# Block compression of an attention layer: its first matrix product with blocks as weights on column halves, and two transposes behind it

## What was changed

The 62 block columns of a step are padded with two zero columns to 64 and become the weights. Keys use columns 0 to 63 of the array and values columns 64 to 127, so each writes its own half of the partitions of one PSUM bank; the 256 columns of first-layer weights are the moving operand. Keys and values take turns step by step, VectorE announces the blocks after every fourth step, and both ring buffers are released at one value of the semaphore. The result has the blocks on the partitions, so that after the gelu it is transposed twice (128x128 each) and copied from PSUM before the second layer.

```diff
@@ -1095,13 +1095,14 @@
     with ExitStack() as stack:
         def sb(name, shape):
             return stack.enter_context(nc.sbuf_tensor(name, shape, F32))
-        blocks = sb("cmp_blocks", [P, 2, 16, N2])
-        x = sb("cmp_x", [P, 4 * N2])
-        t = sb("cmp_t", [P, 4 * N2])
+        blocks = sb("cmp_blocks", [P, 2, 16, HD])
+        x = sb("cmp_x", [P, 2 * P])
+        t = sb("cmp_t", [P, 2 * P])
+        xT = sb("cmp_x_turned", [P, 2, P])
         root = sb("cmp_root", [P, N2])
         sq = sb("cmp_sq", [P, N2])
         for kv in range(2):
-            core.used_up[core.plan[f"cmp{kv}"][0]] = (f["products_done"], f["products_done"].value(kv + 1))
+            core.used_up[core.plan[f"cmp{kv}"][0]] = (f["products_done"], f["products_done"].value(1))
         with nc.Block("compress") as block:
             @block.sync
             def _(sp):
@@ -1110,22 +1111,27 @@
             @block.vector
             def _(dve):
                 dve.wait_ge(f["misc_loaded"].sem, f["misc_loaded"].value(128))
-                for kv in range(2):
-                    for m in range(16):
+                dve.memset(blocks[:, :, :, N2:HD], 0.0)
+                for m in range(16):
+                    for kv in range(2):
                         last = dve.tensor_scalar(
-                            blocks[:, kv, m, :].rearrange("p (g c) -> p g c", g=2),
+                            blocks[:, kv, m, 0:N2].rearrange("p (g c) -> p g c", g=2),
                             shifted[:, kv, :, 2 * m:2 * m + 16 * (NC_CMP - 1) + 1:16],
                             core.param("cmp_pos", 16 * kv + m, 1), None, ALU.add)
-                    last.then_inc(f["made"].sem, 1)
-
-                dve.wait_ge(f["products_done"].sem, f["products_done"].value(2))
-                core.v_chain(dve, dve.tensor_copy(x[:, :], core.bank(0, P, 4 * N2)))
+                    if m % 4 == 3:
+                        last.then_inc(f["made"].sem, 1)
+
+                dve.wait_ge(f["products_done"].sem, f["products_done"].value(1))
+                core.v_chain(dve, dve.tensor_copy(x[:, :], core.bank(0, P, 2 * P)))
                 core.v_chain(dve, dve.tensor_tensor(t[:, :], x[:, :], x[:, :], ALU.mult))
                 core.v_chain(dve, dve.tensor_scalar(t[:, :], t[:, :], 0.044715, 1.0, ALU.mult, ALU.add))
                 dve.tensor_tensor(t[:, :], t[:, :], x[:, :], ALU.mult).then_inc(f["squared"].sem, 1)
                 dve.wait_ge(f["exped"].sem, f["exped"].value(1))
                 core.v_chain(dve, dve.tensor_scalar(t[:, :], t[:, :], 1.0, 0.5, ALU.add, ALU.mult))
                 dve.tensor_tensor(x[:, :], t[:, :], x[:, :], ALU.mult).then_inc(f["made"].sem, 1)
+                dve.wait_ge(f["turned"].sem, f["turned"].value(1))
+                dve.tensor_copy(xT[:, :, :].rearrange("p h c -> p (h c)"), core.bank(4, P, 2 * P))\
+                    .then_inc(f["copied"].sem, 1)
                 dve.wait_ge(f["summed"].sem, f["summed"].value(1))
                 dve.tensor_copy(VC[:, :], core.bank(2, NC_CMP, P))
                 dve.wait_ge(f["rooted"].sem, f["rooted"].value(1))
@@ -1138,20 +1144,26 @@
 
             @block.tensor
             def _(pe):
-                for kv in range(2):
-                    c, w = core.chunk(f"cmp{kv}")
+                chunks = [core.chunk(f"cmp{kv}") for kv in range(2)]
+                for c, _ in chunks:
                     core.await_chunk(pe, c)
-                    pe.wait_ge(f["made"].sem, f["made"].value(kv + 1))
-                    for ht in range(2):
-                        last = products(pe, core.bank(0, P, N2, (2 * kv + ht) * N2),
-                                        [(w[:, m, ht * P:(ht + 1) * P], blocks[:, kv, m, :]) for m in range(16)])
-                    last.then_inc(f["products_done"].sem, 1)
-                pe.wait_ge(f["made"].sem, f["made"].value(3))
-                products(pe, core.bank(1, P, N2), [(w2[:, 0, ht, :], x[:, ht * N2:(ht + 1) * N2]) for ht in range(2)])
+                for m in range(16):
+                    if m % 4 == 0:
+                        pe.wait_ge(f["made"].sem, f["made"].value(m // 4 + 1))
+                    for kv, (_, w) in enumerate(chunks):
+                        last = pe.matmul(core.psum[HD * kv:HD * kv + HD, 0, 0:2 * P], blocks[:, kv, m, :],
+                                         w[:, m, 0:2 * P], start=m == 0, stop=m == 15)
+                last.then_inc(f["products_done"].sem, 1)
+                pe.wait_ge(f["made"].sem, f["made"].value(5))
+                for ht in range(2):
+                    last = pe.transpose(core.bank(4, P, P, ht * P), x[:, ht * P:(ht + 1) * P], core.const("ident"))
+                last.then_inc(f["turned"].sem, 1)
+                pe.wait_ge(f["copied"].sem, f["copied"].value(1))
+                products(pe, core.bank(1, P, N2), [(w2[:, 0, ht, :], xT[:, ht, 0:N2]) for ht in range(2)])
                 for g in range(2):
                     last = products(pe, core.bank(2, NC_CMP, HD, g * HD),
-                                    [(x[:, (2 + ht) * N2 + g * NC_CMP:(2 + ht) * N2 + (g + 1) * NC_CMP],
-                                      w2[:, 1, ht, 0:HD]) for ht in range(2)])
+                                    [(xT[:, ht, HD + g * NC_CMP:HD + (g + 1) * NC_CMP], w2[:, 1, ht, 0:HD])
+                                     for ht in range(2)])
                 last.then_inc(f["summed"].sem, 1)
                 pe.wait_ge(f["normed"].sem, f["normed"].value(1))
                 pe.matmul(core.bank(3, P, N2), core.const("blocks"), sq[:, :], start=True, stop=True)\
@@ -1166,15 +1178,15 @@
                 core.functions(act, LOG_EXP)
                 act.wait_ge(f["summed"].sem, f["summed"].value(1))
                 act.activation(sq[:, :], core.bank(1, P, N2), ACT.Square).then_inc(f["normed"].sem, 1)
-                act.wait_ge(f["turned"].sem, f["turned"].value(1))
+                act.wait_ge(f["turned"].sem, f["turned"].value(2))
                 core.s_chain(act, act.activation(root[:, :], core.bank(3, P, N2), ACT.Ln, bias=core.eps[:, 0:1],
                                                  scale=1.0 / HD))
                 act.activation(root[:, :], root[:, :], ACT.Exp, scale=-0.5).then_inc(f["rooted"].sem, 1)
     core.consumed += 2
     f["misc_loaded"].advance(128)
-    f["made"].advance(3)
-    f["products_done"].advance(2)
-    for k in ("squared", "exped", "summed", "rooted", "silued", "normed", "turned"):
+    f["made"].advance(5)
+    f["turned"].advance(2)
+    for k in ("products_done", "copied", "squared", "exped", "summed", "rooted", "silued", "normed"):
         f[k].advance(1)
```

## What the kernel has to compute

```python
def compress_blocks(t, pos, w1, w2):
    B, S, G, D = t.shape
    nc = (S - CMP_BLOCK) // CMP_STRIDE + 1
    idx = jnp.arange(nc)[:, None] * CMP_STRIDE + jnp.arange(CMP_BLOCK)[None, :]
    blocks = t[:, idx] + pos[None, None, :, None, :]
    flat = blocks.transpose(0, 1, 3, 2, 4).reshape(B, nc, G, CMP_BLOCK * D)
    return jax.nn.gelu(flat @ w1) @ w2
...
        kc = rms_norm(compress_blocks(ckv[:, :, 0], cmp_pos[layer, 0], cmp_w1[layer, 0], cmp_w2[layer, 0]), gains[5])
        vc = compress_blocks(ckv[:, :, 1], cmp_pos[layer, 1], cmp_w1[layer, 1], cmp_w2[layer, 1])
```

## Where the time went without the edit

| | |
|---|---|
| time, median of 3 runs | 2888.23 us (2880.66 to 2930.06) |
| the profiled execution's own time | 2882.36 us |
| span of the profiled execution | 2880.6 us |
| mean granted clock of TensorE over the span | 0.945 |
| TensorE matmul busy | 2617.0 us (91%) |
| TensorE weight load busy | 1363.2 us (47%) |
| VectorE busy | 977.1 us (34%) |
| ScalarE busy | 657.8 us (23%) |
| GpSimd busy | 222.9 us (8%) |
| mean memory traffic | 118 GB/s |

### Profiler output for the unedited kernel

The page is one execution under the profiler, slowest core; times in us unless marked ns, Lnnn a source line. Parts: engine busy times, 40 slices in busy tenths (PEclk is TensorE's granted clock), DMA queues, the critical chain, the costliest instruction groups (busy, mean ns, idle before and its releaser), DMA issues. The chain is left out here.

```text
span 2880.6 us, 27576 instructions
## 1 busy us (share of the span) xinstructions
PE 2617.0 (91%) x9684; PEld 1363.2 (47%) x9685; DVE 977.1 (34%) x2218; ACT 657.8 (23%) x1399; POOL 222.9 (8%) x361
## 2 busy tenths in 40 slices
PE   7998888999999999998789998699996979969996
PEld 3446554444434333344455464444444457534443
DVE  1101654011166756721351832412113146231112
ACT  2210565000010110003261311311112327321111
POOL 0000121000100010000010001100001012110001
PEclk9996799999999999999899999899998989979997
DMA  4623000112225435521000011579513100059933
GB/s 173 169 88 124 23 30 1 59 58 88 88 109 208 180 121 221 213 106 67 1 1 1 0 62 71 208 291 366 200 73 119 44 1 2 1 200 338 373 116 124
DMA packets 50817, 339.53 MB, mean 118 GB/s; under 512 B 6752, under 2 KB 9632, under 8 KB 33298
## 3 DMA queue, kind: packets, MB, share of 16 engines
q1 hardware_dynamic: 32370, 274.40, 25.4%
q0 software_dynamic: 10848, 36.81, 3.5%
q10 hardware_dynamic: 7488, 26.84, 2.3%
HBM read 296.77 MB, written 40.21 MB: 117 GB/s over the span
## 5 line engine op out<-in xcount | busy, mean ns | idle before, releaser
L189 PE MATMUL banks<-H,ring 128*128 128x512 f32 (+3 forms) x1840 | 765.7, 574 | 31.7 <-ACT H L230 17.8
L189 PEld LDWEIGHTS banks<-H,ring 128*128 128x128 f32 (+1 forms) x1840 | 351.1, 192 | 438.4 <-issue 424.5
L189 PE MATMUL banks<-gate_up_w,H 128*128 x800 | 355.6, 598 | 0.0
L189 PEld LDWEIGHTS banks<-gate_up_w,H 128*128 128x128 f32 x800 | 150.0, 193 | 169.7 <-issue 169.6
L189 PE MATMUL banks<-hidden,ring 128*128 128x512 f32 x512 | 221.8, 594 | 1.6 <-PEq L358 1.6
L189 PE MATMUL banks<-down_w,hid_t 128*128 x400 | 180.0, 593 | 2.0 <-DVE hid_t L2285 2.0
L189 PEld LDWEIGHTS banks<-hidden,ring 128*128 128x128 f32 x512 | 96.8, 190 | 126.0 <-issue 126.0
L2278 DVE TENSOR_TENSOR hid<-silu_a,banks 128x256 f32<-128x256 f32 x50 | 21.1, 421 | 331.1 <-ACT silu_a L2347 232.2
L189 PE MATMUL banks<-ring,H 128*128 128x128 f32 (+3 forms) x480 | 121.4, 416 | 2.6 <-PEq L535 2.6
L423 DVE SCALAR_TENSOR_TENSOR mlp_down_scaled<-ring,silu_c,mlp_down_scaled 128x512 f32<-128x512 f32 x168 | 121.6, 766 | 3.0
L189 PEld LDWEIGHTS banks<-down_w,hid_t 128*128 128x128 f32 x400 | 76.0, 190 | 97.0 <-issue 97.0
(11 more groups left out here) (389 smaller groups left out, 3044.2 us busy)
## 6 DMA issues: line engine op xcount, KB each, us to landing
ring<-in_weights SPq DMA_DIRECT2D x70, 2048.0 KB, 10.1
gate_up_w<-in_experts SPq DMA_DIRECT2D x32, 2048.0 KB
down_w<-in_experts SPq DMA_DIRECT2D x32, 1024.0 KB, 7.4
y_rows<-H ACTq DMA_DIRECT2D x50, 512.0 KB, 7.0
bias_tables<-bias_table SPq DMA_DIRECT2D x1, 6400.0 KB
h_rows<-down_w SPq DMA_DIRECT2D x10, 512.0 KB, 3.0
bias_tiles<-bias_tables SPq DMA_DIRECT2D x12, 256.0 KB, 2.9
X<-in_xT SPq DMA_DIRECT2D x4, 512.0 KB, 6.7
```

The costliest lines, as they stand in the source:

```text
L189: last = pe.matmul(out, lhsT, rhs, start=n == 0, stop=n == len(pairs) - 1)
```

## Forecast, written ahead of the run

TensorE works alone around the change, limited by weight loads. Matmuls -12.4, earlier start -1, transposes and copy +1.5, bias tiles +3.5 sum to -8.4 us; from executions of 2881 to 2888 us, 2876 us is predicted, range 2863 to 2890.

## Measured

Run time went down by 0.82%.

The changed kernel takes 2861.34 us, the median of 5 runs (2856.3 to 2868.1). With two more runs beside the three above, the kernel before takes 2887.5 us (median of 5, 2880.66 to 2930.06). The ratio is 0.9918, with a 95% interval of 0.9894 to 0.9942; on 2882 us that is 24 us, between 17 and 31. In the two profiled executions the span falls from 2880.6 to 2855.5 us, by 25.1 us.

What follows compares the result with a forecast made beforehand.

Steps and rivals of the forecast that it cites:

- the chances: Whole kernel: faster by over 2% 0.01, within 2% 0.97, slower 0.02.
- the term of the first layer's matmuls: Compression's first layer: 64 instructions at 134 ns, 8.6 us at higher clock, 17.1 at lower; 15 us taken, 12.4 us saved.
- the charge for the bias tiles: Before the attention: both ring slots released at once, so bias tiles queue behind 4 MB; 3.5 us charged.
- What bounded the layer before: Compression's first layer: weight loads limit TensorE at clock 0.50, 128 instructions in 27.4 us, 214 ns each.
- The strongest other way: First layer: halves run one after the other at the lower clock, 28.9 us; kernel ends 5 us later, at 2893 us.
- The earlier start: First layer: starting after a quarter of VectorE's blocks gives 1 us more.
- Transposes and copy: Before the second layer: two transposes, a copy of 0.42 us and handoffs come onto the path, about 1.5 us.
- merely shifted: Attention after the compression: it starts after the changed part, so the summed -8.4 us should reach the end.

## Afterwards

### Why the prediction was right in direction and too small in size

The forecast was a gain of 8.4 us, 2876 us with a range of 2863 to 2890. Measured are 2861.34 us, just under the range, and a gain of 24 us (17 to 31). The direction was right, and the time lies within 2% as the chances had it (0.97); the size was about a third, because the term of the first layer's matmuls was 5.1 us too small, the charge for the bias tiles 2.7 us too large, and one effect, 3.6 us in the attention stage that follows, was not in the sum.

**Main cause.** The first layer of the compression takes 10.0 us instead of 27.5. Two things do this, each shown by a run. First, 256 moving columns per matmul, where 62 went, go with a rise of TensorE's clock from 1.2 to 2.4 GHz in the middle of the layer; the layer before ran 27.5 us at 1.2 GHz. With the old orientation and only the moving columns doubled by repeating them, the clock rose after 3.2 us and the layer took 16.1 us. Second, the column halves work side by side. With all keys multiplied first and then all values, so that neighbours share a half, the layer took 15.6 us, one matmul every 0.427 us at the low clock, where the changed kernel does two in that time. So the swap without the overlap is worth 27.5 - 15.6 = 11.9 us, about as much as the clock alone in the old orientation (11.4 us), and the overlap takes another 5.6 us. These shares depend on the order: had the clock stayed low, the overlap would be worth nearly all of the gain, as 64 instructions one after the other would take 27.3 us and 32 pairs 13.7 us (an estimate from the pace of 0.427 us).

**What bounded the layer before.** The prediction said weight loads, at 214 ns each. That held: with twice the moving columns the pace at the low clock was still 3.2 us for 15 instructions, 0.21 us each, and 12.87 us for 115 at the higher clock, 0.11 us each. Nor was it a fixed cost of an instruction. In the second layer of the kernel before, also at the low clock, matmuls with about as many moving columns (64) but weight tiles of only 31 columns took 1.06 us for eight, 0.13 us each:

```profile
278.61 1.06 PE L189 MATMUL banks<-cmp_w,cmp_x 128*31 128x64 f32 x8
```

**The matmuls: the step that failed.** The prediction put 64 instructions at 134 ns each for the higher clock and twice that for the lower, from matmuls on column halves in a later attention stage, assumed that the clock would mostly stay low, and came to 15 us, 12.4 us saved. The layer took 10.0 us, 17.5 us saved. Both parts were off. A pair takes 0.427 us at the low clock, 214 ns per instruction and not 268, and at the higher clock 38 instructions take 4.15 us, 109 ns each and not 134: the overlap is complete, so that 32 pairs would be 13.7 us even at the low clock. And the clock did not stay low: it rose 5.9 us into the layer.

The price was the busy time of that group of attention matmuls over their number, 67 ns for 128 columns. They run in short bursts, and the busy time of a burst also holds what its last matmuls take behind their start. Two bursts of the kernel before, at clock 1.00, show the pace alone:

```profile
2405.81 1.09 PE L722 MATMUL banks<-attn_o_turned,oV 128*64 128x128 f32 x16
2409.61 1.31 PE L722 MATMUL banks<-attn_o_turned,oV 128*64 128x128 f32 x20
```

Four more matmuls add 0.22 us, 55 ns each, or 110 ns for 256 columns, and this is what the changed layer shows. With that price and the prediction's own mix of the two clocks the layer would have come to 15 x 110 / 134 = 12.3 us (an estimate), so that some 2.7 us of the miss are the price and 2.3 us the clock.

The Trainium skill, on the page "TensorEngine Tiling (Array Packing)", section "Performance Considerations", names this very move, swapping the operands and using two column tiles when the moving side has at most 64 columns; its overview puts the speedup at up to two times. The trace agrees for the overlap: at the low clock a pair took 0.427 us, and with all keys first a single matmul of the same form took 0.427 us as well.

**The strongest other way.** The rival was halves that run one after the other at the low clock, 28.9 us for the layer and 2893 us for the kernel. (The 2893 us were counted from 2888 us, the forecast of 2876 from some 2884; from the same start the rival comes to about 2889.) With the halves taken one after the other the layer took 15.6 us, because the clock rose there too; at the low clock its pace of 0.427 us times 64 would have made 27.3 us, so the rival's price was about right and its condition did not occur.

**The earlier start.** Starting the layer after a quarter of VectorE's blocks was forecast to give 1 us, and gave 1.0 (246.04 against 247.07), although VectorE's first block came 0.5 us later in that execution (244.40 against 243.9). Within the changed kernel, blocks announced only once started the layer 4.9 us later, left its length at 9.9 us and delayed the attention by 4.4 us.

**Transposes and copy.** The two transposes and the copy ahead of the second layer were forecast at 1.5 us, and measured 1.2: the second layer starts 1.26 us after the gelu's end, and started 0.05 us after it before.

**The bias tiles behind 4 MB.** The prediction charged 3.5 us because both ring buffers are now released at once and the bias tiles of the attention queue behind their 4 MB. Measured were 0.84: from the attention's first matmul to its first score it took 265.16 to 269.87, 4.71 us, against 282.47 to 286.34, 3.87 us. The two released ring loads leave at about 256 us, and in the 9 us up to 265.1 us the transfers run at 355 GB/s, 3.2 MB, so that most of the 4 MB has passed when the tiles are asked for.

**What the sum lacked.** Up to the attention's first score the terms give 1.0 + 17.5 - 1.2 - 0.8 = 16.5 us, which is what the two traces show (286.34 against 269.87). Another 3.6 us are won in the first attention stage, which the prediction took to be merely shifted and whose instructions are unchanged: its clock rises 5.9 us after the first score instead of 12.5, and from first to last score it takes 34.0 us instead of 37.6. Across eight profiled executions this goes with the clock of the first layer: four with the layer at the low clock took 37.3 to 37.6 us, four in which it rose took 33.9 to 35.1. What ties the two together is not shown. The remaining 5.0 of the 25.1 us between the two spans lie later, within what executions of the old layer differ by among themselves, and are not explained.

### What to carry to other kernels

A stretch where TensorE shows 100% busy can still run at half its clock: look at the granted clock of the stretch first, and where the moving operand is thin and weight loads set the pace, price the operands' swap at both levels of the clock. Two matmuls on the two column halves cost the time of one here only because they were issued in turn; the order of the loops decides it. When a stretch changes its clock, look at the next stage too: 3.6 us were won there here, in no row of the stretch that was changed.

### What the runs showed of the hardware that was not expected

- Doing more was faster: with every block's 62 columns streamed twice, results thrown away, the layer went from 27.5 to 16.1 us and the kernel to 0.9957 of its time (0.9941 to 0.9974), since the clock rose after 3.2 us where it had stayed at 0.50 for 27.5 us with matmuls busy for 27.43 of them. Ahead of that layer the clock had even fallen while TensorE was busy: with 24 moving columns per matmul it was busy for all of 238 to 242 us, and within them the clock went from 1.00 to 0.50.
- The clock of one stretch went with that of the next although it had been back at 0.50 in between: after a first layer that reached 2.4 GHz, the clock was at 0.50 for 7 to 11 us ahead of the attention's first score and rose 5.9 to 6.5 us after it; after a layer that did not, it had been at 0.50 for 45 us or more and rose 11.7 to 12.5 us after it.
